# A hybrid decoder trunk on one core: the experts' weights laid out in runs of 1 KB a partition instead of 8 KB

## The chip, the cores and the metric

The kernel runs on one core of a Trainium2 chip. The metric is device time in microseconds (us), the median of several executions. The profile is one further execution, recorded by the hardware profiler. In it PE is TensorE, PEld its weight loads, DVE is VectorE, ACT is ScalarE, POOL is GpSimd and SP is SyncE. A q behind an engine's name (ACTq, SPq) is its sequencer, which issues DMAs and waits on semaphores; q1 and q10 are DMA queues, fed by SyncE and ScalarE. The core has 16 DMA engines, which all queues share.

## The reference

Two layers, for 512 tokens of width 1024 in float32. Each layer projects x through one input matrix and feeds two parallel groups, a gated linear recurrence and a latent attention of four heads; their outputs are joined, projected, added to x and normalised. Then comes the mixture of experts, which is where the change lies:

```python
def moe_ffn(x2, router_w, router_bias, w_exp_gate, w_exp_up, w_exp_down):
    expert_idx, gates = route(x2, router_w, router_bias)   # 2 of 16 experts a token
    ...
    def expert_block(args):
        xb, e = args
        hb = jax.nn.silu(xb @ w_exp_gate[e]) * (xb @ w_exp_up[e])
        return hb @ w_exp_down[e]
    ...
    return jax.ops.segment_sum(y_sorted * g_sorted[:, None], tok, num_segments=n_tok)
```

`w_exp_gate` and `w_exp_up` are 1024 x 512 an expert, `w_exp_down` is 512 x 1024: 6 MB an expert, 16 experts, 2 layers.

## The kernel before, in words

The program is written engine by engine, with semaphores by hand. Each layer first does its dense part (some 300 us), with weights in chunks of 512 KB that go through four slots `raw_a`. Then the router's result is laid down: GpSimd scatters the token rows by indirect DMA into `xbuf` in memory, sorted by expert, in sub-blocks of 32 rows (SUB). There are 40 sub-blocks a layer for this input, at least one an expert.

**A sub-block.** SyncE fetches it from `xbuf` into a slot of `xg` (`fetch`, 128 KB: four lanes of 256 columns by 32 rows, so 128 partitions of 1 KB). GpSimd copies it to `xs` (`take_rows`), TensorE transposes it (`turn_x`), VectorE copies it to `xt`. TensorE multiplies by gate and up (`gate_up`, 64 matmuls), ScalarE takes the Silu into `sg`, VectorE multiplies into `hb`, TensorE transposes `hb`, VectorE copies to `ht`, TensorE multiplies by the down weights (`down`, 32 matmuls, a sub-block late), VectorE copies to `yb`, and SyncE stores it in `xbuf`. TensorE works a sub-block ahead, so that these hand-overs lie beside matmuls.

**SyncE's order.** Fetches and stores go in fours: `fetch_quad` waits until slots are free and the fetches before have landed, then issues four; `store_quad` waits for four sub-blocks' `yb`, then issues four; and so on in turn, in one instruction stream. GpSimd waits for a whole four to land.

**The experts' weights.** They stay in `ring`, which has room for three experts (DEEP = 3), each with 8 chunks for gate and up and 4 for down (128 partitions x 1024 columns x 4 B a chunk). `load` issues one DMA of 4 MB (gate and up, `gu_in`) or 2 MB (down, `dn_in`). SyncE loads experts 0 to 2 during the end of the dense part. From there ScalarE does it: when its last Silu of expert e is done it issues gate and up of expert e + 3, waits until TensorE has freed the down weights of expert e - 1, and issues down of expert e + 2. Its next Silu stands behind both issues:

```python
with act.Fori(0, blocks) as b:
    act.wait_ge(S["gud"], g)
    nc.scalar.activation(sg[0:2 * SUB, :], bank[0][2 * SUB:P, 0:WIDE], ACT.Silu).then_inc(S["sgs"], 1)
    act.reg_add(g, g, 1)
if e + DEEP < N_EXP:
    load(act, gu_in, ly, e + DEEP)
if e and e + DEEP - 1 < N_EXP:
    act.wait_ge(*due("dn_free", e))
    load(act, dn_in, ly, e + DEEP - 1)
```

In memory the weights are `we`, laid out on the host as [layer, expert, 6, 128, 2048]: for each pair of chunks, and each partition, 2048 columns (8 KB) in one run.

Lines of the profile: L358 `fetch`, L377 the store, L268 `load`, L672 the matmuls of `gate_up`, L682 those of `down`, L655 `turn_x`, L717 the transposition of `hb`, L938 the Silu, L1432 GpSimd's copy.

Of the kernel before, what the change touches and what calls it, by code (L numbers as in the profile page):

```python
# [12 lines left out]
P = 128  # L13
D = 1024
SEQ = 512
DEPTH = 2
# [6 lines left out]
N_EXP = 16  # L23
# [14 lines left out]
CH = 1024  # L38
RA = 4
RING = 12  # L40
PAIRS = RING // 2
# [3 lines left out]
DEEP = 3  # L45
MAX_SUBS = N_EXP - 1 + SEQ * 2 // SUB
ROUNDER = float(2 ** 23)
FILLS = (MAX_SUBS + 7 + LANES - 1) // LANES
QUAD = 4
LAND = 16 * QUAD  # L50

# [53 lines left out]
def build(nc, a, out):  # L106
    with ExitStack() as ctx:
        base = (nc.sbuf_base + 63) // 64 * 64

        def at(kb, name, shape, dt=F32):  # L110
            return nc.alloc_sbuf_tensor_at(name, shape, dt, offset=base + int(kb * KB))

        def sem(name):
            return ctx.enter_context(nc.semaphore(name))
# [13 lines left out]
        ring = at(34, "ring", [P, DEEP * RING, CH])  # L128
# [25 lines left out]

        xg = at(179, "xg", [P, 3 * QUAD, WIDE])
        yb = at(191, "yb", [P, 2 * QUAD, WIDE])
        xt = at(199, "xt", [P, 2, LANES, SUB])
# [59 lines left out]
        pre, first, tmp2, dst = sel, rank, masked, use  # L217
# [27 lines left out]
        gu_in, dn_in = ([sem(f"{n}{r}") for r in range(DEEP)] for n in ("gu_in", "dn_in"))  # L245
# [16 lines left out]

        def load(eng, which, ly, e):

            first, pairs = (0, range(0, 4)) if which is gu_in else (8, range(4, 6))
            first += (DEEP - 1 - e % DEEP) * RING
            dst = ring[:, first:first + 2 * len(pairs), :].rearrange("p (t c) n -> p t (c n)", c=2)
            eng.dma_start(dst, a["we"][ly, e, pairs[0]:pairs[-1] + 1].rearrange("t p n -> p t n")).then_inc(which[e % DEEP], 16)  # L268

        def layer(ly):  # L270

# [30 lines left out]
        with nc.Block() as block:  # L302
            @block.sync
            def _(sp):
# [13 lines left out]
                sp.reg_mov(x_goal, 0)  # L318
                sp.reg_mov(y_goal, 2 * LAND)
                sp.reg_mov(taken, 2)  # L320
                sp.reg_mov(gy, 1)
                sp.wait_ge(cst_in, 16)
                for ly in range(DEPTH):
# [18 lines left out]
                    sp.wait_ge(*due("pv", HEADS))  # L342
                    sp.wait_ge(*due("nrm_l", QT + KT + LT))
                    load(sp, gu_in, ly, 0)
                    load(sp, dn_in, ly, 0)
                    sp.wait_ge(*due("nrm_l", sum(SQ_GROUPS)))
                    load(sp, dn_in, ly, 1)
                    sp.wait_ge(*due("a_lo", N_CHUNK))
                    sp.wait_ge(*due("opd", 2 + TT))
# [6 lines left out]
                    def fetch(v, at_slot):  # L356

                        sp.dma_start(xg[:, at_slot, :], lanes(xbuf[v])).then_inc(xg_in, 16)  # L358

                    def fetch_quad():  # L360

                        sp.wait_ge(S["xcp"], taken)
                        sp.wait_ge(xg_in, x_goal)
                        for _ in range(QUAD):
                            fetch(bass.ds(sp.snap(xrow, min_val=0, max_val=MAX_SUBS + 3), 1), bass.ds(sp.snap(slot, min_val=0, max_val=3 * QUAD - 1), 1))
                            sp.reg_add(xrow, xrow, 1)
                            sp.reg_add(slot, slot, 1)
                        sp.reg_mod(slot, slot, 3 * QUAD)
                        sp.reg_add(x_goal, x_goal, LAND)
                        sp.reg_add(taken, taken, QUAD)  # L370

                    def store_quad():
# [7 lines left out]
                        sp.reg_mod(yslot, yslot, 2 * QUAD)  # L380
                        sp.reg_add(y_goal, y_goal, LAND)

# [6 lines left out]
                    for k in range(QUAD, 2 * QUAD):  # L389
                        fetch(slice(k, k + 1), slice(k, k + 1))  # L390
                    sp.reg_add(x_goal, x_goal, 2 * LAND)
                    sp.reg_add(next_taken, taken, subs)
# [567 lines left out]
            def _(dve):  # L960
# [4 lines left out]
                y_base, y_k = dve.alloc_register("d_ybase"), dve.alloc_register("d_yk")  # L965
                dve.reg_mov(y_base, LAND)
                nc.vector.memset(eps, EPS)
# [26 lines left out]
                for ly in range(DEPTH):  # L994
# [307 lines left out]
                    def take_y():  # L1302

                        dve.reg_alu(y_goal, y_k, 2, ALU.logical_shift_right)
                        dve.reg_mul(y_goal, y_goal, LAND)
                        dve.reg_add(y_goal, y_goal, y_base)
# [231 lines left out]
```

## Time and profile before

| | us |
|---|---|
| median of 3 runs | 1367.91 (1363.93 to 1369.43) |
| the profiled execution | 1365.98 |
| its span, first to last instruction | 1364.0 |
| experts of layer 1, layer 2 (first of ScalarE's loads to the last `down`) | 301 to 635, 976 to 1309 |

| engine | busy us | share |
|---|---|---|
| TensorE | 1055.9 | 77% |
| VectorE | 521.9 | 38% |
| ScalarE | 299.7 | 22% |
| GpSimd | 138.3 | 10% |

The shares are means over the span; the dense parts and the experts have different limits. In rows of `timeline` kind, the bracket at the end is how long the engine sat idle before the instruction and what ended that. DMA issues have the time that the issuing sequencer spent on them, not the transfer's; "to landing" is from issue to the last semaphore update.

### The profile page before, as it was taken

How to read it: one execution, taken by the hardware profiler on the slowest of the kernel's cores; microseconds unless marked ns; L12 is line 12 of the kernel's file. 1: busy time of each engine (PE TensorE's matmuls, PEld its weight loads, DVE VectorE, ACT ScalarE, POOL GpSimd, SP SyncE). 2: the span in 40 equal slices, each digit the busy share in tenths (PEclk: the TensorE clock that was granted, in tenths of full speed). 3: DMA queues.
4: the chain of work that ended last, by engine and by line, in shares of the span. 5: the costliest groups of instructions: out<-in, count | busy, mean ns of one | idle time of the engine just before them, and what ended most of it. 6: DMA issues, size and time to landing. Idle time of an engine off the chain costs nothing.

```text
span 1364.0 us, 27123 instructions
## 1 busy us (share of the span) xinstructions
PE 1055.9 (77%) x10708; PEld 693.7 (51%) x10708; DVE 521.9 (38%) x1017; ACT 299.7 (22%) x501; POOL 138.3 (10%) x154
## 2 busy tenths in 40 slices
PE   7999889994949494976079998899939869494930
PEld 6877657852515252533068776578515435252520
DVE  5367585731202120213563675857302112120217
ACT  4236663310000000001132366633100000000001
POOL 0200000020000000000522000100200000000007
PEclk9999999997969796978579999999969879796975
DMA  9522115588959696752512221165958859686714
GB/s 367 197 71 71 57 63 235 213 338 302 407 210 383 231 372 238 305 209 84 195 47 93 76 71 55 66 241 216 406 214 321 356 206 373 226 354 233 282 50 174
DMA packets 67438, 293.49 MB, mean 215 GB/s; under 512 B 4256, under 2 KB 26016, under 8 KB 42272
## 3 DMA queue, kind: packets, MB, share of 16 engines
q10 hardware_dynamic: 21376, 165.68, 30.9%
q1 hardware_dynamic: 41376, 109.93, 21.8%
q0 software_dynamic: 4608, 16.78, 3.2%
q8 instruction: 56, 0.92, 0.3%
q14 instruction: 22, 0.18, 0.0%
HBM read 263.01 MB, written 29.36 MB: 214 GB/s over the span
## 4 chain that ended last, share of the span: by engine, by line
PE 39%; DMA 27%; SPq 12%; issue 11%; DVE 8%; ACT 2%; POOL 1%; POOLq 0%; DVEq 0%; ACTq 0%
DMA xg<-xbuf 20%; PE bank L424 7%; PE bank L426 7%; PE bank L425 7%; PE bank L672 6%; SPq L358 6%; PE bank L682 6%; SPq L377 5%; DMA xbuf<-yb 4%; DVE x L1361 2%; DMA xbuf<-x,small 1%; PE bank L534 1%; DMA yg<-xbuf,small 1%; PE bank L655 1%; POOL xbuf L1421 1%
## 5 line engine op out<-in xcount | busy, mean ns | idle before, releaser
L672 PE MATMUL bank<-ring,xt 128*32 128x256 f32 x5120 | 294.6, 382 | 5.8 <-issue 2.4
L672 PEld LDWEIGHTS bank<-ring,xt 128*32 128x32 f32 x5120 | 160.8, 110 | 116.0 <-issue 18.3
L682 PE MATMUL bank<-ring,ht 128*32 128x256 f32 x2560 | 171.5, 413 | 18.4 <-DVE yb L1309 18.3
L938 ACT ACTIVATE sg<-bank 64x256 f32<-64x256 f32 x80 | 30.4, 380 | 655.6 <-PE bank L672 655.6
L655 PE MATMUL bank<-cst,xs 128*128 128x128 f32 x156 | 36.4, 318 | 145.7 <-POOL xs L1432 145.7
L1323 DVE TENSOR_TENSOR hb<-bank,sg 64x256 f32<-64x256 f32 x80 | 33.3, 417 | 294.4 <-ACT sg L938 293.6
L682 PEld LDWEIGHTS bank<-ring,ht 128*32 128x32 f32 x2560 | 80.6, 117 | 82.3 <-issue 27.6
L424 PE MATMUL bank<-xt_hi,hi_a 128*128 128x512 f32 x272 | 108.8, 400 | 3.7 <-DVE xt_lo L986 3.7
L425 PE MATMUL bank<-xt_lo,hi_a 128*128 128x512 f32 x272 | 107.3, 394 | 0.0
L426 PE MATMUL bank<-xt_hi,lo_a 128*128 128x512 f32 x272 | 107.2, 394 | 0.0
L655 PEld LDWEIGHTS bank<-cst,xs 128*128 128x128 f32 x156 | 16.4, 147 | 178.4 <-POOL xs L1432 150.0
L1432 POOL COPY xs<-xg 128x256 f32 x78 | 31.2, 400 | 631.1 <-DMA xg<-xbuf 320.5
L1333 DVE COPY xt<-bank 128x256 f32<-128x256 f32 x80 | 32.7, 408 | 143.5 <-PE bank L655 143.5
L1309 DVE COPY yb<-bank 128x256 f32 x80 | 33.9, 424 | 138.8 <-PE bank L682 93.7
L757 ACT ACTIVATE hi_a<-raw_a 128x1024 fp32r<-128x1024 f32 (+1 forms) x62 | 61.6, 999 | 112.9 <-PE bank L426 112.9
L1001 DVE TENSOR_TENSOR lo_a<-raw_a,hi_a 128x1024 fp32r<-128x1024 f32 (+1 forms) x62 | 71.3, 1153 | 18.2 <-ACT hi_a L757 18.2
L424 PE MATMUL bank<-hi_a,n_hi 128*128 128x512 f32 x144 | 59.9, 416 | 1.7 <-ACT v L801 1.7
L424 PEld LDWEIGHTS bank<-xt_hi,hi_a 128*128 128x128 f32 x272 | 52.1, 191 | 15.7 <-DVE lo_a L979 2.8
L433 PE MATMUL bank<-cst,x 128*128 128x128 f32 x64 | 14.1, 404 | 57.2 <-POOL x L1411 49.3
L425 PEld LDWEIGHTS bank<-xt_lo,hi_a 128*128 128x128 f32 x272 | 52.0, 191 | 11.2 <-issue 0.5
L426 PEld LDWEIGHTS bank<-xt_hi,lo_a 128*128 128x128 f32 x272 | 51.9, 191 | 10.9
L426 PE MATMUL bank<-hi_a,n_lo 128*128 128x512 f32 x144 | 56.7, 394 | 0.0
(226 smaller groups left out, 1409.1 us busy)
## 6 DMA issues: line engine op xcount, KB each, us to landing
ring<-we_in ACTq DMA_DIRECT2D x26, 4096.0 KB, 16.4
ring<-we_in ACTq DMA_DIRECT2D x26, 2048.0 KB, 21.5
raw_a<-wm_in SPq DMA_DIRECT2D x50, 512.0 KB, 3.4
ring<-we_in SPq DMA_DIRECT2D x6, 4096.0 KB, 13.8
ring<-we_in SPq DMA_DIRECT2D x6, 2048.0 KB, 13.6
xbuf<-yb SPq DMA_DIRECT2D x88, 128.0 KB
xg<-xbuf SPq DMA_DIRECT2D x80, 128.0 KB
xbuf<-cst SPq DMA_DIRECT2D x14, 512.0 KB, 9.1
```

The source lines that it names most:

```text
L358: sp.dma_start(xg[:, at_slot, :], lanes(xbuf[v])).then_inc(xg_in, 16)
L377: sp.dma_start(lanes(xbuf[bass.ds(sp.snap(yrow, min_val=0, max_val=MAX_SUBS + 3), 1)]), yb[:, bass.ds(sp.snap(yslot, min_val=0, max_val=2 ...
L424: nc.tensor.matmul(o, wh, mh, start=first, stop=False)
L425: nc.tensor.matmul(o, wh, ml, start=False, stop=False)
L426: return nc.tensor.matmul(o, wl, mh, start=False, stop=last)
L655: m = nc.tensor.transpose(bank[2][:, c * P:(c + 1) * P], rows[:, c * P:(c + 1) * P], ident)
L672: m = nc.tensor.matmul(bank[0][j * SUB:(j + 1) * SUB, 0:WIDE], xt[:, k % 2, k // 2, :], chunk(e, 4 * (1 - j // 2) + k // 2)[:, c0:c0 + WID ...
L682: m = nc.tensor.matmul(bank[5][j * SUB:(j + 1) * SUB, 0:WIDE], ht[:, t % 2, t // 2, :], chunk(e, 8 + t)[:, j * WIDE:(j + 1) * WIDE], start ...
L757: nc.scalar.activation(hi(n % RA)[:, 0:w], raw(n % RA)[:, 0:w], ACT.Copy).then_inc(S["a_hi"], 1)
L1001: nc.vector.tensor_tensor(lo(n % RA)[:, 0:w], raw(n % RA)[:, 0:w], f(hi(n % RA)[:, 0:w]), ALU.subtract).then_inc(S["a_lo"], 1)
L1309: nc.vector.tensor_copy(yb[:, bass.ds(dve.snap(yslot, min_val=0, max_val=7), 1), :].rearrange("p o n -> p (o n)"), bank[5][:, 0:WIDE]).the ...
L1323: nc.vector.tensor_tensor(hb[0:2 * SUB, :], bank[0][0:2 * SUB, 0:WIDE], sg[0:2 * SUB, :], ALU.mult).then_inc(S["hbd"], 1)
```

## The change

In memory the same weights are cut into runs of 256 columns (1 KB) a partition: [layer, expert, 48, 128, 256]. Each DMA moves the same bytes to the same places of `ring`, from 8 times as many source runs. The program is otherwise the same.

```diff
+PIECE = 256
...
         def load(eng, which, ly, e):

-            first, pairs = (0, range(0, 4)) if which is gu_in else (8, range(4, 6))
-            first += (DEEP - 1 - e % DEEP) * RING
-            dst = ring[:, first:first + 2 * len(pairs), :].rearrange("p (t c) n -> p t (c n)", c=2)
-            eng.dma_start(dst, a["we"][ly, e, pairs[0]:pairs[-1] + 1].rearrange("t p n -> p t n")).then_inc(which[e % DEEP], 16)
+            first, chunks = (0, 8) if which is gu_in else (8, 4)
+            slot, n = (DEEP - 1 - e % DEEP) * RING + first, CH // PIECE
+            dst = ring[:, slot:slot + chunks, :].rearrange("p c (k n) -> p (c k) n", n=PIECE)
+            eng.dma_start(dst, a["we"][ly, e, first * n:(first + chunks) * n].rearrange("t p n -> p t n")).then_inc(which[e % DEEP], 16)
...
+    we = we.reshape(DEPTH, N_EXP, PAIRS, P, 2 * CH // PIECE, PIECE)
+    we = np.moveaxis(we, 4, 3).reshape(DEPTH, N_EXP, -1, P, PIECE)
```

No instruction changes its place; what changes is the shape of the weight DMAs. ScalarE's stream at the end of expert 0 and of expert 1 of the first layer, before:

```order
L938 ACTIVATE sg<-bank 64x256
L939 ISA
L936 COMPARE_AND_BRANCH
L268 DMA ring<-we_in 128x4x2048
L935 TENSOR_LOAD small
L935 ISA x2
L936 UNCONDITIONAL_BRANCH
L938 ACTIVATE sg<-bank 64x256
L939 ISA
L936 COMPARE_AND_BRANCH
L268 DMA ring<-we_in 128x4x2048
L268 DMA ring<-we_in 128x2x2048
```

The same place of the changed kernel, where line numbers are one higher:

```order
L937 COMPARE_AND_BRANCH
L269 DMA ring<-we_in 128x32x256
L936 TENSOR_LOAD small
L936 ISA x2
L937 UNCONDITIONAL_BRANCH
L939 ACTIVATE sg<-bank 64x256
L940 ISA
L937 COMPARE_AND_BRANCH
L269 DMA ring<-we_in 128x32x256
L269 DMA ring<-we_in 128x16x256
```

The DMAs stand where they stood, between the last Silu of an expert and the first of the next, with 32 runs of 256 columns a partition for 4 of 2048, and 16 for 2.

## Rows read from the trace of the kernel before

**Rows 1.** The page: chain that ended last, queues, DMA issues (KB each, us to landing)

```profile
PE 39%; DMA 27%; SPq 12%; issue 11%; DVE 8%; ACT 2%; POOL 1%; POOLq 0%; DVEq 0%; ACTq 0%
DMA xg<-xbuf 20%; PE bank L424 7%; PE bank L426 7%; PE bank L425 7%; PE bank L672 6%; SPq L358 6%; PE bank L682 6%; SPq L377 5%; DMA xbuf<-yb 4%; DVE x L1361 2%; DMA xbuf<-x,small 1%; PE bank L534 1%; DMA yg<-xbuf,small 1%; PE bank L655 1%; POOL xbuf L1421 1%
...
q10 hardware_dynamic: 21376, 165.68, 30.9%
q1 hardware_dynamic: 41376, 109.93, 21.8%
...
ring<-we_in SPq DMA_DIRECT2D x6, 4096.0 KB, 13.8
```

**Rows 2.** Busy time of each engine by stretch: experts, dense parts

```profile
core 0: us, PE busy (x) PEld busy (x) DVE busy (x) ACT busy (x) POOL busy (x), PEclk, DMA share, GB/s
301.00:601.00 300.00, 214.94 (x3314) 113.62 (x3314) 46.29 (x133) 12.93 (x34) 12.82 (x32) 0.86 0.78 302
982.00:1288.00 306.00, 226.89 (x3460) 119.57 (x3462) 48.75 (x140) 12.96 (x35) 14.02 (x35) 0.86 0.75 292
...
0.00:301.00 301.00, 279.81 (x1571) 216.19 (x1572) 180.80 (x322) 128.62 (x204) 27.99 (x28) 0.99 0.46 178
```

**Rows 3.** Waits (us, times, longest): 301 to 601 us, then 982 to 1288 us

```profile
POOL xs L1432 <- DMA xg<-xbuf: 139.4, 9, 32.8
...
PE bank L655 <- POOL xs L1432: 73.2, 4, 20.3
...
POOL xs L1432 <- DMA xg<-xbuf: 151.5, 9, 33.4
...
PE bank L655 <- POOL xs L1432: 62.4, 4, 22.4
...
PE bank L682 <- DVE yb L1309: 15.7, 1, 15.7
```

**Rows 4.** ScalarE in order of time, around 360 us

```profile
363.96 0.38 ACT L938 ACTIVATE sg<-bank 64x256 f32<-64x256 f32 x1 [5.94 <-PE bank L672]
370.15 0.38 ACT L938 ACTIVATE sg<-bank 64x256 f32<-64x256 f32 x1 [5.81 <-PE bank L672]
```

**Rows 5.** DMA traffic from 602.6 to 610 us (queue: packets, MB, share)

```profile
DMA  2222222222222222222222222222222222222222
...
DMA packets 718, 0.71 MB, mean 96 GB/s; under 512 B 22, under 2 KB 718, under 8 KB 718
...
q1 hardware_dynamic: 718, 0.71, 27.2%
```

**Rows 6.** DMA traffic from 345.48 to 368.04 us

```profile
DMA packets 1446, 9.58 MB, mean 425 GB/s; under 512 B 52, under 2 KB 311, under 8 KB 311
...
q10 hardware_dynamic: 1177, 9.28, 97.8%
q1 hardware_dynamic: 267, 0.27, 3.3%
```

**Rows 7.** DMA traffic from 305 to 600 us

```profile
q10 hardware_dynamic: 10343, 81.32, 70.1%
q1 hardware_dynamic: 8085, 8.03, 8.1%
```

**Rows 8.** ScalarE's issues of loads: experts 0 and 12 of each layer

```profile
301.15 0.42 ACTq L268 DMA_DIRECT2D ring<-we_in  x1
...
566.90 0.94 ACTq L268 DMA_DIRECT2D ring<-we_in  x2
...
975.60 0.39 ACTq L268 DMA_DIRECT2D ring<-we_in  x1
...
1260.01 0.93 ACTq L268 DMA_DIRECT2D ring<-we_in  x2
```

**Rows 9.** End of the first layer's experts: TensorE's timeline, then the chain

```profile
601.89 0.69 PE L655 MATMUL bank<-cst,xs 128*128 128x128 f32 x2 [10.16 <-POOL xs L1432]
...
632.95 1.97 PE bank L682 x32
```

**Rows 10.** The chain between 338 and 372 us (start, us, what)

```profile
344.42 0.65 SPq L358
...
345.48 22.56 SPq L358
```

**Rows 11.** DMA traffic and issues from 323.8 to 345.48 us

```profile
q1 hardware_dynamic: 774, 0.77, 11.8%
...
xg<-xbuf SPq DMA_DIRECT2D x6, 128.0 KB
xbuf<-yb SPq DMA_DIRECT2D x4, 128.0 KB
```

**Rows 12.** Timeline: SyncE's first fetches, GpSimd's copy after them

```profile
299.14 28.44 SPq L358 DMA_DIRECT2D xg<-xbuf  x8
...
323.80 0.40 POOL L1432 COPY xs<-xg 128x256 f32 x1 [28.05 <-DMA xg<-xbuf]
```

**Rows 13.** The line of `load`: durations of issues in ns, min/median/max

```profile
L268 ACTq DMA_DIRECT2D ring<-we_in x52: 374/381/757, 301.1 to 1278.7; - x52
L268 SPq DMA_DIRECT2D ring<-we_in x6: 367/449/512, 220.0 to 258.6; - x6
```

## The prediction

> **What bounds the kernel now.** I read the page first. The profiled execution took 1365.98 us with a span of 1364.0 us, and the biggest item of the chain that ended last is no engine's work but the landing of `xg<-xbuf`, 20% of the span, with another 12% in SyncE's own queue [rows 1]. The table by stretches says where: TensorE is busy 280 of 301 us ahead of the experts of the first layer, but only 215 of 300 us among them, and 227 of 306 us in the second layer [rows 2]. The waits of these stretches name the cover: TensorE sat 73.2 us in four long waits for `xs`, which GpSimd copies from a fetched sub-block, and 62.4 and 15.7 us in the second layer [rows 3]. A sub-block takes TensorE 6.2 to 6.3 us when nothing is late (idle time of ScalarE between two Silus 5.8 to 5.9 us, the Silu 0.38) [rows 4].
>
> Why are fetches of 128 KB late? With nothing else moving, 696 data packets of 1 KB passed in 7.4 us at a DMA share of a steady two tenths, 27.2% of sixteen engines, which is four of them; and 22 small packets (each DMA engine's signal at the end) for 696/128 = 5.4 DMAs is four signals a DMA. So **a fetch or a store runs on four of the sixteen DMA engines**, 32 packets each, and a packet costs an engine 7.4 x 4 / 696 = 42.5 ns by count, 46 ns by its recorded duration [rows 5]. Beside the weights it is another picture: in 22.56 us SyncE's queue q1 moved 267 packets, one in 338 ns on each of four engines, while q10 (ScalarE's queue, the weights in packets of 8 KB) kept all sixteen at 425 GB/s. 9.28 MB at 97.8% of sixteen engines is 312 ns a packet. 
>
> Third, are these four engines full? Between 305 and 600 us q10 moved 81.32 MB, 620 packets of 8 KB an engine: 193 us. q1 moved 8085 packets, 2021 on each of the four: 86 us. Together 279 of 295 us, 95% [rows 7]. So the wait for `xg` is the visible end of a stage that is limited by four DMA engines, and TensorE's idle 151 us are not free for the taking.
>
> **The change part by part.** SyncE, ScalarE and all others issue the same DMAs in the same order; each weight DMA has eight times the packets at an eighth of the size.
>
> *Bandwidth.* 620 packets of 312 ns become 4960 of 42.5 to 46 ns: 193 us become 211 to 228 us in this stretch, +18 to +35 us a layer for the four engines. By pace: an expert (2.5 sub-blocks of 40) needs 48 x 0.312 + 160 x 0.0425 = 21.8 us of one of the four engines now, and the experts really went by at (566.90 - 301.15)/12 = 22.15 us in the first layer and (1260.01 - 975.60)/12 = 23.7 us in the second [rows 8]: 98% and 92% of what the engines can do. Afterwards an expert needs 384 + 160 packets, 23.1 to 25.0 us, middle 24.1; at the same 95% that is 25.4 us. Twelve steps in two layers: 24 x 25.4 - 12 x (22.15 + 23.7) = 610 - 550 = **+60 us**.
>
> *Fetches.* Their turn now waits for 42.5 ns instead of 312: four fetches beside weights land in 128 x 85 ns = 11 us instead of 45. While the engines are full this only trades the wait for `xs` for one for weights or for ScalarE. It is worth something after the last gate/up load, when nothing more has to be loaded than 4 + 2 + 2 MB: in the first layer from 566.90 us, with 10.16 us of wait for `xs` at 601.89 us, to the last `down` at 634.9 us [rows 8, 9]. I take 5 us of these 10 for each layer: **-10 us**.
>
> *The queue's depth.* SyncE shows a cost that ScalarE does not have yet. Its issue of one fetch takes 0.65 us as a rule, but 22.56 us at 345.48 us, and that is a piece of the chain [rows 10]. How much stood in the queue? It was empty at 323.80 us, when GpSimd got the last fetch. Until 345.48 us six fetches and four stores were issued, 10 x 132 = 1320 packets with their signals; 774 had moved; (1320 - 774)/4 = 136 an engine were waiting [rows 11, 12]. So an issue is held when some 136 packets an engine wait. ScalarE's 52 issues take 0.37 to 0.76 us [rows 13], with 33 + 17 packets an engine for the 4 MB and the 2 MB. After the change these are 257 + 129. If the second issue has to wait until the first is all in the queue, ScalarE is held for 257 - 136 = 121 packets, 5.1 us at 42.5 ns, 10.6 us when fetches take every second turn; if the first is held too, for 250 packets, 10.6 us, or with all 160 packets of fetches and stores between them 410 x 44 ns = 18 us. ScalarE's Silu stands behind these two issues, VectorE's `hb` behind that, and TensorE's next transposition behind `hb`: whatever exceeds the 6.2 us to the next Silu stops TensorE. Held for h, an expert takes h + 1.5 x 6.25 = 14.5 to 20 us for h up to 10.6, less than the 25.4 that the DMA engines ask, and 27.4 us for h = 18. What ends last is then still the DMA engines unless h reaches 16 us; I add nothing for it in the sum and 24 x (27.4 - 25.4) = 48 us to its upper end. SyncE's own last three loads before the experts, issued until 258.6 us, have 257 + 257 + 129 = 643 packets an engine, and would hold it for (643 - 136) x 46 ns = 23 us, until 282 us; its first fetch starts at 299.14 us [rows 12, 13]: nothing.
>
> The Trainium skill has a rule for this (Perfetto Trace Analysis, DMA Instruction — HWDGE): the profiled interval of such an instruction runs until all its descriptors have been generated, and the engines begin early when the buffer fills up. By that rule both issues are held for what does not fit, which is the 18 us and the upper end, 1466 us; the row of SyncE shows a hold, and no run so far shows one of ScalarE's.
>
> **The sum.** 1365.98 + 60 - 10 = 1416 us. The median of the runs shown, 1367.91 us, lies 2 us above the profiled one: **1418 us**. The forecast's own range: at 42.5 ns and 95%, 24 x 24.3 - 550 = +33, less 20 for the whole of both tails: 1381; at the upper end 48 us for the longer hold and 24 x (26.3 - 25.4) = 22 us for 46 ns: 1488 us.
>
> **The rivals.**
> - *Faster: the fetches' freedom wins.* The same bytes, but the four engines, now idle 5% because stores and fetches come in lumps, are filled evenly, packets cost 42.5 ns or less, and both tails lose their 10 us. 24 x 23.1 - 550 - 20 = -16 us: 1352 us, and 1335 where the lumps of fetches, too, find an even place (another 17 us). For it: 151 us of waits that all begin at a starved fetch [rows 3]. Against it: 279 of 295 us are already used [rows 7]. It decides below 43 ns and if ScalarE isn't held for more than about 13 us.
> - *Much slower: a packet of 1 KB costs the weights more than the fetches.* No row shows more than about 100 packets of 1 KB in a us (96 GB/s [rows 5]), and the change asks for 16/0.044 = 360. In [rows 5] it is plainly the four engines that are full, so I take 42.5 to 46 ns; but at 60 ns an expert needs 384 x 60 + 160 x 42.5 = 29.8 us, at 95% 31.4: 24 x 31.4 - 550 = +204, 1560 us. If the rate stayed at 100 in a us, 6144 packets an expert would take 61 us and the kernel some 2300; I give that end no weight. An engine's packets now follow each other at a distance of 128 KB in memory instead of 1 MB.
> - *No change:* bandwidth lost and tail won cancel, or the packets stay at 8 KB because the target rows lie together. Source runs of 1 KB speak against the latter.
>
> **How the numbers follow.** About 0.5% (7 us) is what this measurement can tell from no change. Forecast (DMA engines at 1 KB cost, ScalarE held or not) 0.65, of which 0.04 within 7 us; faster rival 0.18, of which 0.02 within 7 us; much slower 0.12; no change 0.05. Faster 0.16, same 0.11, slower 0.73. The range goes from 1345 (most of the faster rival) to 1500 us, just above the forecast's own 1381 to 1488; it leaves out the much slower case and the far end of the faster one.
>
> **What would show it.** Packets of q10 go from 21376 [rows 1] to 26 x 6 x 1024 + 512 + 896 = 161,152. The longest issue of a fetch falls from 22.6 us to under 6, and the wait of `xs` for `xg` from 291 us (139.4 and 151.5 [rows 3]) to under 150. ScalarE's issues grow from 0.38 us to 5 us and more for one of each pair at least, and TensorE's new waits lead to `hb` behind the Silu or to weights. The pace of experts is 25 us. A 4 MB load of SyncE lands in about 15 us instead of 13.8 [rows 1]. The prediction is wrong in its bandwidth term if q10's share per MB doesn't rise by 9 to 18%, and in its direction if the pace falls under 22 us.

## The result, and the profile after

The changed kernel takes 1440.19 us (median of 4 runs, 1437.48 to 1445.88) against 1365.92 us (4 runs, 1361.34 to 1369.43): a ratio of 1.0551, 95% interval 1.0502 to 1.0601, or 74 us slower. 1418 was forecast, with a range of 1345 to 1500. The profiled execution took 1438.08 us (its span is 1436.3 us), 72.1 us more than the 1365.98 us of the profiled execution before.

The page of the changed kernel: the chain by engine and by line, the queues (packets, MB, share of 16 engines), the loads (KB each, us to landing). It answers [rows 1].

```profile
PE 59%; ACTq 11%; issue 10%; DVE 9%; DMA 6%; ACT 2%; POOL 1%; SPq 1%; POOLq 0%; DVEq 0%
...
q10 hardware_dynamic: 161152, 165.68, 36.9%
q1 hardware_dynamic: 73632, 109.93, 22.7%
...
ring<-we_in ACTq DMA_DIRECT2D x26, 4096.0 KB, 22.5
...
ring<-we_in SPq DMA_DIRECT2D x6, 4096.0 KB, 15.8
```

DMA fell from 27% of the chain to 6% and SyncE's queue from 12% to 1%. ScalarE's queue, which had no share at all, has 11%, and TensorE's went from 39 to 59%. The wait has moved from the fetches to the sequencer that issues the weights. The stretches (columns as in [rows 2]) show that it happened among the experts:

```profile
0.00:301.00 301.00, 278.94 (x1605) 214.82 (x1606) 181.50 (x324) 128.87 (x205) 28.01 (x28) 1.00 0.51 178
301.00:601.00 300.00, 201.94 (x2847) 105.25 (x2851) 38.94 (x114) 10.65 (x28) 11.62 (x29) 0.82 0.87 270
```

The dense part is as it was. Among the experts the DMA share rose from 0.78 to 0.87 while the rate fell from 302 to 270 GB/s, and ScalarE's instructions in these 300 us, which are its Silus, are 28 instead of 34.

Waits of the whole changed kernel (us in total, times, longest), which answer to [rows 3]:

```profile
DVE hb L1324 <- ACT sg L939: 560.7, 80, 22.4
...
ACT sg L939 <- issue: 380.7, 23, 28.4
...
PE bank L718 <- DVE hb L1324: 191.0, 24, 17.4
...
POOL xs L1433 <- DMA xg<-xbuf: 72.6, 8, 24.0
```

Read from the bottom up: GpSimd waits 72.6 us for fetches (320.5 us in the whole kernel before, 291 of them in the two stretches of [rows 3]), but TensorE waits 24 times for `hb`, which waits for the Silu, and the Silu waits 23 times for "issue": ScalarE waits for nothing that the profile shows, while its sequencer stands in a DMA issue. The line of `load`, durations of the issues in ns (min/median/max), beside [rows 13]; and that of `fetch`:

```profile
L269 ACTq DMA_DIRECT2D ring<-we_in x52: 374/5635/20463, 299.0 to 1350.3; - x52
...
L359 SPq DMA_DIRECT2D xg<-xbuf x80: 550/1862/5174, 297.9 to 1339.1; - x80
```

ScalarE's issues took 0.76 us at most before. The median is now 5.6 us and the longest 20.5; all 52 add up to 376 us, and those of more than 1 us (the holds) to 367. One pair in the timeline of ScalarE, and TensorE's first instruction behind it:

```profile
340.41 0.38 ACT L939 ACTIVATE sg<-bank 64x256 f32<-64x256 f32 x1 [6.20 <-PE bank L673]
340.55 19.73 ACTq L269 DMA_DIRECT2D ring<-we_in  x2
360.94 0.38 ACT L939 ACTIVATE sg<-bank 64x256 f32<-64x256 f32 x1 [20.14 <-issue]
```

```profile
361.89 0.69 PE L718 MATMUL bank<-cst,hb 128*128 128x128 f32 x2 [13.00 <-DVE hb L1324]
```

A pair of loads holds ScalarE for 19.7 us, the Silu that was due after some 6 us comes after 20, and TensorE stands still for 13.0 us. The DMA traffic during this hold (340.96 to 360.28 us), and of its last four microseconds alone (355.5 to 359.5 us):

```profile
DMA  2969899999999999999999999973332222222222
...
DMA packets 4904, 4.99 MB, mean 258 GB/s; under 512 B 44, under 2 KB 4903, under 8 KB 4903
```

```profile
DMA packets 380, 0.39 MB, mean 96 GB/s; under 512 B 4, under 2 KB 380, under 8 KB 380
...
q10 hardware_dynamic: 191, 0.20, 13.7%
q1 hardware_dynamic: 189, 0.19, 13.4%
```

This pair of rows is the heart of the case. For the first two thirds all sixteen engines are at 9 tenths; then the share falls to 2 tenths, though ScalarE is held all the while. Weights and fetches pass at 191 to 189 packets: one of each in turn, on the four engines that the fetches run on. The trace doesn't name the engine of a packet, but 380 packets in 4 us at two tenths is the rate of four engines in [rows 5]. So the other twelve have emptied their part of the weights and get nothing new, as the sequencer stands in the issue of the second load until the slowest four have room.

### The profile page after: what moved, and what is told of

Same layout as the page of the kernel before. It is cut to its first block, busy times and chain, and to the rows that moved or that the text cites. A ratio compares the mean times of both kernels' runs of the same rounds, so it can differ in the third digit from the quotient of the medians.

```text
span 1436.3 us, 27123 instructions
## 1 busy us (share of the span) xinstructions
PE 1078.5 (75%) x10708; PEld 703.4 (49%) x10708; DVE 520.1 (36%) x1017; ACT 299.6 (21%) x501; POOL 138.6 (10%) x154
## 2 busy tenths in 40 slices
DMA packets 239470, 293.49 MB, mean 204 GB/s; under 512 B 4256, under 2 KB 222624, under 8 KB 238880
## 3 DMA queue, kind: packets, MB, share of 16 engines
q10 hardware_dynamic: 161152, 165.68, 36.9%
## 4 chain that ended last, share of the span: by engine, by line
PE 59%; ACTq 11%; issue 10%; DVE 9%; DMA 6%; ACT 2%; POOL 1%; SPq 1%; POOLq 0%; DVEq 0%
PE bank L673 21%; ACTq L269 11%; PE bank L683 10%; PE bank L425 6%; PE bank L427 6%; PE bank L426 6%; PE bank L718 2%; DMA xg<-xbuf 2%; DVE x L1362 2%; PE bank L656 2%; DMA xbuf<-x,small 2%; DMA xbuf<-yb 1%; PE bank L535 1%; DMA yg<-xbuf,small 1%; ACTq L936 1%
## 5 line engine op out<-in xcount | busy, mean ns | idle before, releaser
L673 PE MATMUL bank<-ring,xt 128*32 128x256 f32 x5120 | 329.6, 415 | 5.7 <-ACT xt L933 2.0
L673 PEld LDWEIGHTS bank<-ring,xt 128*32 128x32 f32 x5120 | 175.4, 120 | 139.3 <-issue 47.6
L718 PE MATMUL bank<-cst,hb 128*128 128x128 f32 x160 | 40.3, 340 | 191.0 <-DVE hb L1324 191.0
L683 PE MATMUL bank<-ring,ht 128*32 128x256 f32 x2560 | 158.1, 388 | 1.1 <-DVE yb L1310 1.1
L718 PEld LDWEIGHTS bank<-cst,hb 128*128 128x128 f32 x160 | 18.1, 158 | 214.1 <-DVE hb L1324 193.7
L426 PE MATMUL bank<-xt_lo,hi_a 128*128 128x512 f32 x272 | 106.7, 392 | 0.0
L683 PEld LDWEIGHTS bank<-ring,ht 128*32 128x32 f32 x2560 | 76.5, 111 | 57.4 <-issue 16.2
L426 PE MATMUL bank<-lo_a,n_hi 128*128 128x512 f32 x144 | 56.7, 394 | 0.0
## 6 DMA issues: line engine op xcount, KB each, us to landing
ring<-we_in SPq DMA_DIRECT2D x6, 4096.0 KB, 15.8
```

The costliest lines, as they stand in the source:

```text
L426: nc.tensor.matmul(o, wh, ml, start=False, stop=False)
L673: m = nc.tensor.matmul(bank[0][j * SUB:(j + 1) * SUB, 0:WIDE], xt[:, k % 2, k // 2, :], chunk(e, 4 * (1 - j // 2) + k // 2)[:, c0:c0 + WID ...
L683: m = nc.tensor.matmul(bank[5][j * SUB:(j + 1) * SUB, 0:WIDE], ht[:, t % 2, t // 2, :], chunk(e, 8 + t)[:, j * WIDE:(j + 1) * WIDE], start ...
L718: m = nc.tensor.transpose(bank[4][:, c * P:(c + 1) * P], hb[:, c * P:(c + 1) * P], ident)
```

## The experiments

Two theories. **A**: four shared engines bound the stage, and the changed kernel loses mostly by the hold, which stops Silus and with them the stores and fetches that should fill these four. **B**: packets of 1 KB cost the time themselves, on whichever engines and in whatever order they are issued. The kernel before ran beside each group: 1367.3, 1370.05 and 1366.64 us.

### The order of the two issues (e1)

The changed kernel, with the 2 MB load issued ahead of the 4 MB one:

```diff
-if e + DEEP < N_EXP:
-    load(act, gu_in, ly, e + DEEP)
 if e and e + DEEP - 1 < N_EXP:
     act.wait_ge(*due("dn_free", e))
     load(act, dn_in, ly, e + DEEP - 1)
+if e + DEEP < N_EXP:
+    load(act, gu_in, ly, e + DEEP)
```

> The changed kernel (1 KB packets), with the two weight issues of ScalarE at the end of an expert in the other order: the 2 MB of down first, then the 4 MB of gate and up. Same packets, same bytes. Theory A (the second issue of a pair is held until the first is wholly in the queue, which takes some 136 packets an engine): 129 packets of down fit at once, so neither issue is held for long; ScalarE's issues fall from up to 20 us to under 3, the 191 us that TensorE waits for hb fall under 40, and the time to 1380 to 1405 us, where only the bandwidth of small packets is left. Theory B (only the four full DMA engines set the time, and the hold is just where the wait shows): 1440 us within 7, the wait turns up at xg or at weights.

Measured: 1414.94 us, ratio 1.0337 (1.0297 to 1.0378). The line of `load` and TensorE's wait:

```profile
L269 ACTq DMA_DIRECT2D ring<-we_in x52: 374/6812/12269, 301.3 to 1327.7; - x52
```

```profile
PE bank L718 <- DVE hb L1324: 173.0, 20, 16.4
```

The hold didn't go: issues of more than 1 us add up to 342 us instead of 367, the longest 12 us instead of 20. As a rule both loads of a pair are held now, for 2 to 12 us each. The idea that the 129 packets of the smaller load would slip in unnoticed ahead of the larger one fell, and the time lies above A's range and below B's. But 25 us came back with the same packets (29 by the two ratios), so not all of the 74 us is B's.

### The size of a run (e2, e3, e4)

The changed kernel with one number changed, 2 KB, 4 KB and 512 B:

```diff
-PIECE = 256
+PIECE = 512    # e2; 1024 in e3, 128 in e4
```

> Runs of 512 columns (2 KB). A 4 MB load has 129 packets an engine, a 2 MB load 65. Theory A (hold by queue depth): the first issue fits into 136 places, so the second is not held: most of the loss is gone, 1360 to 1385 us. Theory B (loss by packets' fixed cost alone, some 4 ns of the 42.5 of a 1 KB packet): a loss in proportion to packets, (4 x 81 - 312)/(8 x 42.5 - 312) = 12/28 of 74 us: 1398 us.

> Runs of 1024 columns (4 KB), 65 and 33 packets an engine. Theory A: no hold, and a fetch's turn waits 158 ns for a weight packet instead of 312: 1350 to 1368 us. Theory B: 4/28 of 74 us lost, 1376 us.

> Runs of 128 columns (512 B), 513 and 257 packets an engine. A packet of 512 B is put at 23 to 27 ns. Theory A: hold of 513 - 136 = 377 packets at 25 to 50 ns, 9 to 19 us as at 1 KB, and 16 x 25 = 400 ns for 8 KB instead of 340: 1500 to 1550 us. Theory B: (400 - 312)/28 of 74 us: about 1600 us. If the descriptor generator, not the DMA engines, limits 1 KB packets, twice the packets would take twice the time a load: over 1750 us.

Measured: 2 KB 1386.65 us, 1.0136 (1.0096 to 1.0177); 4 KB 1366.61 us, 0.9995 (0.997 to 1.002); 512 B 1498.78 us, 1.097 (1.0925 to 1.1015). 2 KB lies 2 us above A's range and 11 below B's figure; 4 KB lies in A's, and 512 B just under A's and 100 us under B's. The issues of `load` in e2 and in e3, in this order:

```profile
L269 ACTq DMA_DIRECT2D ring<-we_in x52: 374/2312/17026, 299.0 to 1299.5; - x52
```

```profile
L269 ACTq DMA_DIRECT2D ring<-we_in x52: 374/381/10977, 304.3 to 1282.3; - x52
```

GpSimd's wait for fetches in e3:

```profile
POOL xs L1433 <- DMA xg<-xbuf: 357.0, 21, 35.6
```

At 4 KB the issues take their 0.38 us again as a rule, and the wait for fetches is back at 357 us: the kernel has its old bound and its old time (1379.26 us in the execution with this trace). A had expected no hold, and the longest issue took 11 us. At 2 KB the holds add up to 270 us and TensorE still waits 125.9 us for `hb`, yet only 19 us are lost. Twice as many packets as at 4 KB cost 20 us, again twice as many 54 us, and runs of 512 B 59 us more. These last show in the profile as 79,872 packets of 2 KB and not as 319,488 of 512 B (81,280 packets of q10 in all; the other 1408 are 512 of 4 KB and the signals).

### Freeing the four engines (e5, e6)

Fetches and stores keep their bytes, but one DMA takes one lane of four sub-blocks instead of four lanes of one, so that the slowest dimension is 32 rows and no longer four lanes. e5 does it with runs of 8 KB, e6 with runs of 1 KB (shortened, the fetches alone; the stores likewise):

```diff
-for _ in range(QUAD):
-    fetch(...)      # xg[:, slot, :] <- lanes(xbuf[v])
+for j in range(LANES):
+    sp.dma_start(xg[j * SUB:(j + 1) * SUB, at_slots, :],
+                 xbuf[v, :, j * WIDE:(j + 1) * WIDE].rearrange("b r c -> r b c")).then_inc(xg_in, 16)
```

> The kernel before (8 KB weight packets), with the four fetches or stores of a quad cut otherwise: one DMA for each lane (32 partitions) of four sub-blocks, instead of one for each sub-block (128 partitions in 4 lanes). Same bytes, same packets of 1 KB, same number of DMAs, but 16 DMA engines each with 2 x 4 packets instead of four with 32. Theory A (the experts are limited by four DMA engines that carry all fetches and stores beside their share of weights): the limit goes, TensorE sets the pace with 40 x 6.27 = 251 us a layer instead of 334: 1210 to 1260 us, the wait of xs for xg falls from 320 us to under 80. Theory B (fetches are late because the weights fill all engines and every queue takes turns): the turns stay, 1330 to 1366 us.

> The changed kernel (1 KB weight packets) with fetches and stores over 16 engines as in the run before. Theory A: an expert needs 384 + 40 packets an engine, 18.9 us at 44.5 ns, against 15.7 us of TensorE; the hold of ScalarE, which in the changed kernel waits for the queue of the four slow engines to fall to some 110 packets, shrinks to (257 - 110) x 46 ns = 6.8 us, all under TensorE's next 6.2 us or nearly: 1230 to 1290 us, slower than the 8 KB version with the same spread by 1 to 5%. Theory B (the hold is generation of descriptors at a rate of its own): holds stay at 8 to 20 us and the time above 1350 us.

Measured: e5 1200.45 us, 0.876 (0.8715 to 0.8805); e6 1331.02 us, 0.9731 (0.9686 to 0.9775). e5, 400 to 500 us (columns as in [rows 2]), its waits, and its chain by engine:

```profile
400.00:500.00 100.00, 95.74 (x1520) 51.42 (x1514) 20.73 (x60) 5.72 (x15) 6.04 (x15) 0.98 1.02 395
```

```profile
POOL xs L1432 <- DMA xg<-xbuf: 178.2, 25, 17.6
```

```profile
PE 64%; DMA 16%; DVE 9%; issue 6%; ACT 2%; POOL 1%; SPq 1%; ACTq 0%; POOLq 0%; DVEq 0%
```

This is the version that beats both kernels, by 12.4% of the kernel before, 10 us better than A's range. It shows the four engines as the bound of before: nothing changed but which engines carry the fetches and stores, and an expert takes (510.89 - 299.22)/13 = 16.3 us instead of (579.44 - 301.15)/13 = 21.4. TensorE is busy 96% of this stretch. GpSimd still waits 178.2 us for fetches, where A expected under 80, but of these waits only one of 6.5 us reaches TensorE. The DMA engines are full here too: of the 16% of DMA in the chain, 12% are the landing of weights. The Trainium skill says how a DMA gets its engines (DMA: Bandwidth & Descriptors, Why a DMA increments its semaphore by 16 and not by 1): the largest number up to 16 that divides the slowest dimension on both sides. The rows agree: four with four lanes [rows 5], and here 6272 packets under 512 B instead of 4256, which is twelve signals more for each of the 168 fetches and stores.

e6 puts the same change under runs of 1 KB and misses both ranges. Its windows of 400 to 500 us and its two waits, then the traffic of 454 to 462 us, when nothing but weights moves:

```profile
400.00:500.00 100.00, 76.23 (x1136) 39.80 (x1132) 14.97 (x44) 4.18 (x11) 4.41 (x11) 0.88 0.96 301
```

```profile
ACT sg L939 <- issue: 279.8, 22, 21.0
...
PE bank L718 <- DVE hb L1324: 116.1, 24, 10.2
```

```profile
DMA packets 2733, 2.78 MB, mean 348 GB/s; under 512 B 14, under 2 KB 2733, under 8 KB 2733
```

With sixteen engines at work a packet of 1 KB takes 8 us x 16 / 2733 = 47 ns. On four engines alone it was 4 us x 4 / 380 = 42 ns in the changed kernel. 1 KB packets thus reached 348 GB/s, where 8 KB ones reached 425 beside fetches [rows 6]. That is B's share. But the holds are there as well, so e6 alone can't part the two.

### One load with small runs, the other with large (e7, e8)

```diff
+GU_PIECE, DN_PIECE = 2048, 256    # e7; 256, 2048 in e8
...
+piece = GU_PIECE if which is gu_in else DN_PIECE
```

> Gate and up in packets of 8 KB as before, only down in packets of 1 KB (a third of the bytes). The down issue comes second, behind 33 packets an engine, so by the depth theory it is never held, and the next gate/up issue stands behind at most 129 packets: 1366 to 1385 us. If the loss goes by small packets alone: a third of 74 us, 1391 us.

> Gate and up in packets of 1 KB, down in 8 KB as before (two thirds of the bytes are small). The down issue stands behind 257 packets an engine, as in the changed kernel, and by the depth theory is held as long, 8 to 20 us: 1420 to 1440 us, nearly the whole loss. If the loss goes by small packets alone: 1415 us, and if the hold were made by the down load's own 129 packets, there would be none.

Measured, with four-engine fetches as in the changed kernel: e7 1371.51 us, 1.0024 (1.0001 to 1.0047); e8 1430.71 us, 1.046 (1.0395 to 1.0525), both in the range of the depth theory and 16 and 19 us off the other. The issues and waits of e7, then the issues of e8:

```profile
L271 ACTq DMA_DIRECT2D ring<-we_in x52: 374/2636/16180, 302.2 to 1277.5; - x52
```

```profile
ACT sg L941 <- issue: 124.1, 11, 19.8
...
PE bank L720 <- DVE hb L1326: 40.7, 13, 9.6
```

```profile
L271 ACTq DMA_DIRECT2D ring<-we_in x52: 374/504/22298, 302.2 to 1341.3; - x52
```

The median of e8's issues is 0.5 us because the first of each pair, the 4 MB load of 257 packets an engine, returns at once (0.37 us at 396.52, 420.37 and 464.77 us); the 2 MB load behind it, of 17 packets an engine, takes 15.24, 11.24 and 16.13 us. What is held isn't the load that is big, but the one that comes when the queue is full. In e7 it is the next 4 MB load (16.2 us at 396.39 us), behind the packets of the 2 MB one before it; no hold had been expected there. e7 also shows that a hold can lie under another bound: 124 us of Silus waiting for an issue, and the time rose by 0.24%. Both loads in small runs cost 5.5%, the small one alone 0.2% and the large one alone 4.6%.

### The second load a sub-block later (e9, e10)

The 2 MB load is issued behind the first Silu of the next expert, so that no Silu stands behind two issues; e9 is this with the changed kernel, e10 with that of e6 (shortened):

```diff
 nc.scalar.activation(sg..., ACT.Silu).then_inc(S["sgs"], 1)
+if e >= 2 and e + DEEP - 2 < N_EXP:
+    with act.If(b < 1):
+        act.wait_ge(*due("dn_free", e - 1))
+        load(act, dn_in, ly, e + DEEP - 2)
...
-if e and e + DEEP - 1 < N_EXP:
-    act.wait_ge(*due("dn_free", e))
-    load(act, dn_in, ly, e + DEEP - 1)
```

> The changed kernel with the down load of an expert pair issued later: not right behind the 4 MB load, but after the first Silu of the next expert, some 6.2 us on. Same packets, same bytes, fetches still on four engines. Theory A (ScalarE is held until about 100 packets an engine are left of the 257): 6.2 us pass 100 to 140 packets, so the hold shrinks from 8 to 20 us to 1 to 12, the TensorE wait for hb from 191 us to 50 to 120: 1385 to 1420 us. Theory B (the four engines' load alone): 1440 us, the wait moves to weights.

> The same later down load, on the 1 KB kernel with fetches and stores over 16 engines (1331 us, of which TensorE waits 116 us for hb). Here nothing but the hold and the small packets' own cost stands between it and the 8 KB version at 1200 us. Theory A: (257 - 140 - 95) packets at the second issue, no hold of note, the wait for hb goes under 30 us, and only the 9% of bandwidth is left: 1225 to 1260 us. Theory B (1 KB packets cost what is missing by bandwidth alone): 1331 us within 10.

Measured: e9 1423.87 us, 1.0409 (1.0345 to 1.0474); e10 1278.51 us, 0.9356 (0.9299 to 0.9413). Both miss A's ranges, by 4 and by 19 us, and lie below B's. TensorE's wait in e9; then e10's window of 400 to 500 us with that wait, and its q10 and q1 in the same window:

```profile
PE bank L718 <- DVE hb L1325: 140.3, 24, 11.2
```

```profile
400.00:500.00 100.00, 85.53 (x1296) 45.58 (x1288) 17.72 (x52) 4.95 (x13) 5.20 (x13) 0.93 1.08 338
```

```profile
PE bank L718 <- DVE hb L1325: 60.8, 19, 5.7
```

```profile
q10 hardware_dynamic: 29775, 30.34, 96.2%
q1 hardware_dynamic: 3742, 3.40, 11.5%
```

In e10 the engines are nearly full: (29775 + 3742)/16 = 2095 packets in 100 us, 47.7 ns each, against 47 for e6's weights alone. So with sixteen engines the 131 us between e5 and e6 part: 53 us (1278 to 1331) are where ScalarE's issues stand, and at most 78 us (1200 to 1278) the packets' own price; at most, as TensorE still waits 60.8 us for `hb`. The holds themselves didn't shrink: all issues add up to 295 us in e10 and 288 in e6, and to 426 us in e9 against 376 in the changed kernel. What changed is which instructions stand behind them. In e9 the four engines limit again, and only 16 us come back.

### Larger runs with sixteen engines (e11, e12)

e5's fetches and stores with runs of 2 KB and of 4 KB:

> Runs of 2 KB with fetches over 16 engines. A 4 MB load has 129 packets an engine; with the level of about 95 the second issue is held for some 34 packets of 82 ns, 3 to 5 us, less than the 6.2 us to the next Silu. Theory A: nearly nothing lost against the 8 KB version, 1205 to 1235 us. Theory B (loss by small packets, in proportion): 1200 + 12/28 of 131 = 1256 us.

> Runs of 4 KB with fetches over 16 engines, 65 and 33 packets an engine, never a hold. Theory A: equal to the 8 KB version or a little faster, as a fetch's packet waits 158 ns for its turn instead of 312: 1190 to 1205 us. Theory B: 1200 + 4/28 of 131 = 1219 us.

Measured: 1251.43 us, 0.9167 (0.9108 to 0.9226), and 1212.18 us, 0.8867 (0.8814 to 0.892). The first is nearer to B's figure, the second halfway between the two. Neither is free of holds, as A had it: the longest issue took 13.9 and 11.6 us, and TensorE waited 51.7 and 19.9 us for `hb`, so packets and holds aren't parted here. Once the four engines are free, the length of a run matters from 8 KB on (1200, 1212, 1251, 1331 us), where with four engines 8 and 4 KB were equal. None of them beats e5.

## Why the prediction came out as it did

**The bound of before: right.** Fetches and stores run on four of sixteen engines, which are full: e5 took 12.4% off the kernel by changing only that. The turn of one packet for one held for small packets too, 191 to 189.

**The packets' number and price: right.** 161,152 packets of q10, as worked out. What one cost follows from the traffic of the long stretches, of the changed kernel in layer 1 (305 to 600 us) and layer 2 (1004 to 1323 us), of e1 (305 to 587 us) and of e9 (305 to 592 us):

```profile
q10 hardware_dynamic: 69606, 70.92, 77.4%
q1 hardware_dynamic: 8150, 8.09, 8.5%
```

```profile
q10 hardware_dynamic: 71719, 73.08, 73.9%
q1 hardware_dynamic: 9164, 10.01, 9.5%
```

```profile
q10 hardware_dynamic: 68978, 70.28, 79.9%
q1 hardware_dynamic: 7901, 7.85, 8.5%
```

```profile
q10 hardware_dynamic: 69381, 70.69, 79.4%
q1 hardware_dynamic: 8181, 8.12, 8.6%
```

A sixteenth of q10 and a quarter of q1 is what each of the four carried: 6388 packets in 295 us, or 46.2 ns of time for each; 6773 in 319 us, 47.1; 6286 in 282 us, 44.9; 6381 in 287 us, 45.0. In e1 and e9 the four are hardly ever idle. Four engines alone made 95 packets in a us (380 in 4 us above). Counted by half microseconds, what the packets of all engines lack to 92 a us adds up to 0.2 us in e1 and 0.1 us in e9. So 45 ns is what a packet costs on these four, within the 42.5 to 46 of the forecast: between the 42 ns of four engines alone and the 47 of sixteen.

**The pace: too low, and right in layer 1 partly by luck.** ScalarE's first issue of each layer, and that at expert 12, of the changed kernel, against [rows 8]:

```profile
298.95 0.42 ACTq L269 DMA_DIRECT2D ring<-we_in  x1
...
603.12 10.30 ACTq L269 DMA_DIRECT2D ring<-we_in  x2
...
1004.02 0.39 ACTq L269 DMA_DIRECT2D ring<-we_in  x1
...
1323.39 13.06 ACTq L269 DMA_DIRECT2D ring<-we_in  x2
```

12 steps went by at 25.35 us in layer 1, where 25.4 was forecast, and at 26.61 us in layer 2. The term of +60 us was +38 +35 = +73. The step "at the same 95%" took one share for both layers, where [rows 8] had shown 98% in the first and 92% in the second, and the second layer kept its distance (1.3 us an expert, 1.55 before). By these two the forecast would have been 24.6 and 26.2 us, so this step misplaced the loss but didn't make the sum too low. What the sum lacked is the price of a packet, 45 ns for the 44.3 of the middle: 544 packets x 45 ns = 24.5 us an expert for 24.1, some 10 us in all. The rest is the share in layer 1: 24.5 of 25.35 us is 97% and no longer 98%, some 5 us; in layer 2 it is 92% as before. Within rounding these are the 13 us.

**The tails: half right.** -10 us was forecast. From the issue at expert 12 to the last `down` it was 68.0 us before and is 59.8 in layer 1, and 49.2 before and 57.5 in layer 2: -8 and +8 us. In layer 1 the wait for `xs` there is gone, as forecast; in layer 2, whose tail had been 19 us shorter, no such wait was there to be won. Why it grew is not shown: ScalarE was held for 13.1 us at its start (1323.39 us), but for 10.3 us in layer 1 as well. With +73 and 0 the account is closed: 72.1 us were measured.

**"I add nothing for it": wrong.** This is the step that failed in its mechanism. The hold was seen coming, and that it lies under the DMA bound is true only for a part. When the Silu is held, TensorE is held, no stores and fetches arise, and then the four engines themselves run out: by the count above for 5.1 us of 295 in layer 1 and 11.8 of 319 in layer 2. The same packets at the 45 ns of e1 and e9 would have taken 6388 x 1.2 ns = 8 us and 6773 x 2.1 ns = 14 us less. These 22 us agree with the 25 and 16 that e1 and e9 brought back, and the other 50 or so are the packets on the four engines. So theory A has the bound right, and its "mostly by the hold" wrong. The condition that the forecast set, a hold of 16 us and more at every expert, wasn't needed for it. That the forecast still lies near is in part luck: its 95% left 24 x 25.4 x 0.05 = 30 us of idle time for the lumps in which fetches come. In e1 and e9, with the same fetches, that idle time is next to nothing; the 17 us counted in the changed kernel were made by the hold, and the sum had room for them under another name.

**The hold's size: mis-sized.** 5.1 to 10.6 us was worked out from 136 packets an engine. But 136 is what stood in the queue when SyncE's hold *began*; when it ended, 267 more had moved [rows 6], and 136 - 267/4 = 69 were left. The longest single issue took 20.5 us. Two things were missed. The level at which an issue returns is lower; the second loads of the changed kernel that are held for less than 11 us return with 67 to 111 packets an engine left before them and those of e6 with 74 to 116, by counting the packets issued and moved. The holds of 14 us and more end with 26 to 32 on the average of sixteen engines, which is 104 to 129 if all are on four. And the slowest engine counts: while fetches take every second turn on four of them, a packet of weights there takes 4 us x 4 / 191 = 84 ns (355.5 to 359.5 us above), and the other twelve run dry.

**The Trainium skill's rule on such an instruction's interval** (Perfetto Trace Analysis, DMA Instruction — HWDGE) was weighed as the reason for the upper end, by which both loads of a pair are held for what does not fit. The rows agree for the second, as a rule, and not for the first:

```profile
620.63 0.38 ACTq L269 DMA_DIRECT2D ring<-we_in  x1
```

This load of 129 packets an engine, and the 4 MB one at 298.95 us above with 257, returned after 0.4 us; the price falls on the issue behind. The measurement decides: an issue isn't held for what it brings itself, but for what its forerunners left.

**What was to be seen.** The longest fetch issue is 5.2 us (under 6 forecast), the wait for `xg` 73 us (under 150), SyncE's 4 MB load lands in 15.8 us (about 15), TensorE waits for `hb` behind the Silu. q10's share per MB should rise by 9 to 18% and rose by (36.9 x 1436.3)/(30.9 x 1364.0) - 1 = 26%. By this sign, as it was put, the bandwidth term would be wrong. But the recorded intervals of 1 KB packets are longer than their distance (the 106.7% of sixteen engines below), so this mark was badly chosen; the price by count, 45 ns for the 312/8 = 39 of before, is 15%.

**The rivals.** The faster one stood on 42.5 ns and a hold that costs nothing under 13 us; holds reached 20 us and the packets 45 ns. The much slower one asked for 60 ns where none was seen above 48. The distance of 128 KB in memory, which it named, shows no cost on the four engines: weights and fetches together took 42 ns a packet there, fetches alone 42.5 [rows 5].

## What to carry to other kernels

Before costing a transfer by its bytes, count on how many DMA engines it runs, and add up its packets with those of every other queue on the fullest engine: that sum, and not the mean share, was the bound here. When a compute engine issues large DMAs with many packets, ask what its next instruction is and who waits for it; if the queue still holds an earlier load, that instruction comes when the slowest DMA engine has made room. A hold that is shorter than the bound over it is still not free, if the held work is what feeds the bound.

## What was not expected of the hardware

- In the changed kernel an issue behind some 257 packets an engine was held for as long as the slowest engine took, until some 70 to 130 were left, with twelve of sixteen engines empty for the last third of the longer ones (355.5 to 359.5 us above).
- A packet of 1 KB takes 42 ns where four engines work and 47 to 48 where all do. The changed kernel from 369 to 379 us, weights alone, 16 x 10 us / 3350 = 47.8 ns, 344 GB/s:

```profile
DMA packets 3350, 3.44 MB, mean 344 GB/s; under 512 B 4, under 2 KB 3349, under 8 KB 3349
...
q10 hardware_dynamic: 3349, 3.43, 106.7%
```

- The granted clock followed the waits: 0.82 among the experts of the changed kernel, 0.86 before and 0.98 in e5 (400 to 500 us). A matmul of `gate_up` took 415 ns on average, by the page of the changed kernel, and 382 before:

```profile
L673 PE MATMUL bank<-ring,xt 128*32 128x256 f32 x5120 | 329.6, 415 | 5.7 <-ACT xt L933 2.0
```

One of `down` took 388 ns and 413 before, the other way. TensorE was busy for 1078.5 us in all and 1055.9 before; what of the 74 us this makes, if any, wasn't tried.

What stays open is why a hold ends at 70 to 130 packets an engine and not at one number, why the second layer's experts take 1.3 and 1.55 us longer each than the first's in the two kernels, and what the changed kernel would take with no hold at all, as e1 and e9 kept most of theirs.
